# Reordering the matmuls of the state-space output: one bank at a time instead of two banks side by side

### What does this kernel compute?

```python
_, _, xr, xi = lax.associative_scan(combine, (ar, ai, bu_re, bu_im), axis=1)
y = (jnp.einsum('bsgn,gcn->bsgc', xr, c_re.astype(f32))
     - jnp.einsum('bsgn,gcn->bsgc', xi, c_im.astype(f32))).reshape(bsz, s, SSM_WIDTH)
y = y + d_skip.astype(f32) * uf
yg = jax.nn.gelu(y, approximate=False)
out = yg * jax.nn.sigmoid(yg @ w_glu.astype(f32) + b_glu.astype(f32))
```

### Which lines change?

The loop over the quarters `q`, which filled two banks together, becomes a loop over the eight banks. In a bank the three matmuls of a tile now follow each other: the 128-row one, then the two 64-row ones, which lie in the same half of the rows. Before, the eight 128-row matmuls of two banks came first, and then the sixteen 64-row ones, with the two halves in turn. Each tile now starts its own accumulation (`start=True`) and ends it; each bank is signalled after its own last matmul. The operands and the number of matmuls are the same.

```diff
-                    for q in range(4):
-                        fills = st["y"][2 * q:2 * q + 2]
-                        rs = range(4 * q, 4 * q + 4)
-                        at = lambda f, r: main.bank(f)[:, (r % 4) * P:(r % 4 + 1) * P]
-                        for two, f in enumerate(fills):
-                            main.wait_free(pe, f)
-                            for r in rs:
-                                pe.matmul(at(f, r), uT[:, 2 * r + two, :], locT[:, 2 * r + two, :], start=r == rs[0], stop=False)
-                        for r in rs:
+                    for i, f in enumerate(st["y"]):
+                        q, two = i // 2, i % 2
+                        p64 = slice(64 * two, 64 * two + 64)
+                        main.wait_free(pe, f)
+                        for r in range(4 * q, 4 * q + 4):
+                            o = main.bank(f)[:, (r % 4) * P:(r % 4 + 1) * P]
+                            pe.matmul(o, uT[:, 2 * r + two, :], locT[:, 2 * r + two, :], start=True, stop=False)
                             for j in range(2):
-                                for two, f in enumerate(fills):
-                                    p64 = slice(64 * two, 64 * two + 64)
-                                    final = r == rs[-1] and j == 1
-                                    last = pe.matmul(at(f, r), xst[j][p64, r, :], ca8[j][p64, r, :], start=False, stop=final)
-                                    if final:
-                                        main.written(last)
+                                last = pe.matmul(o, xst[j][p64, r, :], ca8[j][p64, r, :], start=False, stop=j == 1)
+                        main.written(last)
```

### Where does the old version spend its time?

One profiled execution on the slowest core, in us unless ns is written; L12 is line 12 of the kernel. 1 busy time (PEld: TensorE's weight loads), 2 busy tenths in 40 slices (PEclk: granted clock), 3 DMA queues, 4 the chain that ended last, 5 costly groups with the idle time before them and its releaser, 6 DMA issues.

```text
span 2792.7 us, 32462 instructions
## 1 busy us (share of the span) xinstructions
PE 2704.0 (97%) x12154; PEld 1515.6 (54%) x12154; DVE 1069.5 (38%) x3023; ACT 784.8 (28%) x1684; POOL 218.6 (8%) x401
## 2 busy tenths in 40 slices
PE   5999999999999999999999999999999999999999
PEld 2477544477744445466655466444564466544444
DVE  3257522199812223344410065113644364512211
ACT  3136400177711112232200066112221264121100
POOL 2000000000000000000060021020000002011000
PEclk9999999999999999999999999999999999999999
DMA  7020000012012220211010011142230103224321
GB/s 264 14 107 29 20 31 30 31 69 73 17 52 79 90 86 28 85 44 42 9 28 31 31 45 36 71 82 81 106 136 30 65 17 104 103 105 178 134 73 47
DMA packets 73019, 188.46 MB, mean 67 GB/s; under 512 B 6972, under 2 KB 9728, under 8 KB 71936
## 3 DMA queue, kind: packets, MB, share of 16 engines
q0 software_dynamic: 26656, 94.84, 10.5%
q1 hardware_dynamic: 45456, 91.16, 9.3%
q10 hardware_dynamic: 752, 0.38, 0.0%
HBM read 143.69 MB, written 43.01 MB: 67 GB/s over the span
## 4 chain that ended last, share of the span: by engine, by line
PE 92%; DVE 3%; issue 2%; ACT 2%; DMA 1%; ACTq 0%; POOL 0%; DVEq 0%
PE psum L1318 32%; PE psum L1282 13%; PE psum L1354 11%; PE psum L1366 6%; PE psum L1297 5%; PE psum L1384 5%; PE psum L1450 4%; PE psum L1381 4%; PE psum L1524 4%; PE psum L1153 1%; PE psum L1509 1%; PE psum L1529 1%; PE psum L1135 1%; PE psum L1208 1%; PE psum L1391 1%
## 5 line engine op out<-in xcount | busy, mean ns | idle before, releaser
L1318 PE MATMUL psum<-RW,hT 128*128 128x512 f32 (+2 forms) x2208 | 923.8, 573 | 7.5 <-ACT hT L2206 4.7
L1318 PEld LDWEIGHTS psum<-RW,hT 128*128 128x128 f32 x2208 | 427.0, 197 | 433.3 <-issue 411.3
L1282 PE MATMUL psum<-RW,RQ 128*128 128x512 f32 x832 | 360.9, 592 | 1.1 <-ACT RQ L2243 1.1
L1354 PE MATMUL psum<-RQ 64*128 64x256 f32 (+5 forms) x1344 | 291.7, 492 | 2.3 <-DVE small L2047 1.5
L2396 ACT ACTIVATE RP<-RP,small 128x1280 f32<-128x1280 f32 (+11 forms) x274 | 251.9, 920 | 131.0 <-DVE small L2047 127.0
L2047 DVE CUSTOM_DVE_ANT_0 RP<-psum,small 128x512 f32<-128x512 f32 (+1 forms) x382 | 201.4, 573 | 178.6 <-PE psum L1354 89.7
L1282 PEld LDWEIGHTS psum<-RW,RQ 128*128 128x128 f32 x832 | 156.3, 190 | 189.3 <-issue 189.3
L1366 PE MATMUL psum<-ident,RP 128*128 128x128 f32 x1388 | 203.7, 281 | 9.8 <-DVE RP L2060 4.6
L2408 ACT ACTIVATE RP<-psum 128x512 f32<-128x512 f32 (+1 forms) x288 | 149.9, 521 | 192.2 <-PE psum L1366 180.4
L1366 PEld LDWEIGHTS psum<-ident,RP 128*128 128x128 f32 x1388 | 149.3, 141 | 81.8 <-issue 68.0
L1354 PEld LDWEIGHTS psum<-RQ 64*128 64x128 f32 (+1 forms) x1344 | 139.2, 186 | 90.4 <-issue 48.9
(11 more groups left out here) (320 smaller groups left out, 2244.5 us busy)
## 6 DMA issues: line engine op xcount, KB each, us to landing
RW<-in_w_in SPq DMA_DIRECT2D x7, 2048.0 KB, 7.9
RW<-in_ev_w_in SPq DMA_DIRECT2D x6, 2048.0 KB, 8.0
RW<-in_od_w_ada SPq DMA_DIRECT2D x6, 2048.0 KB, 7.8
RW<-in_od_w_in SPq DMA_DIRECT2D x5, 2048.0 KB, 7.9
RQ<-in_ev_w_ada SPq DMA_DIRECT2D x4, 2048.0 KB, 21.0
RX<-in_x POOLq DMA_DIRECT2D x16, 512.0 KB, 6.0
y_even<-YR POOLq DMA_DIRECT2D x20, 256.0 KB, 2.3
RP<-y_even POOLq DMA_DIRECT2D x20, 256.0 KB, 2.9
```

The costliest lines, as they stand in the source:

```text
L1282: last = pe.matmul(main.bank(f), yT[:, kk, :], w_buf(n)[:, kk, :], start=kk == 0, stop=kk == KC - 1)
L1318: last = pe.matmul(main.bank(f)[:, 0:nc_], lhs_of(st["lhs"], j["t"], kk), w, start=kk == 0, stop=kk == kn - 1)
L1354: last = pe.matmul(main.bank(f)[:, 0:pc["w"]], q, kk[:, keys], start=i == 0, stop=i == len(u["qk"]) - 1)
```

### How fast was the old version?

| what | value |
|---|---|
| time, median of 3 runs | 2794.7 us (2794.61 to 2795.83) |
| profiled execution: its time, its span | 2794.7 us, 2792.7 us |
| TensorE busy, share of the span | 2704.0 us, 97% |
| share of TensorE in the chain that ended last | 92% |
| VectorE, ScalarE busy | 1069.5 us (38%), 784.8 us (28%) |
| granted TensorE clock, mean | 0.996 of full speed |

### Faster or slower?

The edit cost 0.68% of the run time.

The changed kernel takes 2815.3 us (median of 4 runs, 2813.3 to 2818.7), against 2795.3 us for the kernel before: a ratio of 1.0068 with a 95% interval of 1.0056 to 1.0081. By these medians it is 20.1 us slower; by the ratio it is 19.0 us, between 15.7 and 22.6. All 15 runs on record of the changed kernel lie between 2813.3 and 2818.7 us, with a median of 2814.1. The profiled execution took 2816.4 us, its span is 2814.4 us.

What follows compares the result with a forecast made beforehand. TensorE was taken to set the end; 21.5 us of single steps plus 12.2 us of changes made the loop 33.7 us instead of 15.9, 17.8 us more, giving 2812.5 us for the program, range 2803.0 to 2816.0.

Steps and rivals of the forecast that it cites:

- The bound: TensorE's gapless chain through the quarters L1487 and L1493 into projection L1450: whatever the loop gains or loses reaches the program's end.
- The lost overlap: 64-row passes in the loop, now neighbours in one half, would not overlap: 192 single steps of 0.112 us, 21.5 us.
- The price of a change: In the loop, each change between 128-row and 64-row passes costs 0.19 us; 64 instead of 8, 12.2 us.
- ScalarE: Gelus behind the loop: banks come singly and earlier, but the 7.08 us projection already hides them, so nothing is given back.
- The sum: The loop goes from 15.9 to 33.7 us, 17.8 us more; the program takes 2812.5 us.

### Why the change made the kernel slower, and where the prediction held

**Main cause.** TensorE sets the end, and the changed loop makes it run the same 192 record passes in 33.62 us instead of 15.67, 17.95 us more. Two things add up. Neighbouring passes of 64 rows now lie in the same half of the rows, and the 128 of them no longer run two at a time: 64 more steps of 0.112 us, 7.2 us. And TensorE changes between 128-row and 64-row passes 64 times instead of 8, at 0.193 us each: 56 x 0.193 = 10.8 us. Together 18.0 us. Each of the two costs appeared when it was brought in alone, as told below.

**The bound.** The prediction said that whatever the loop loses goes to the end of the program, since the chain runs through it without a gap. It held: from the projection behind the loop to the end of the span it is 349.8 us before and 350.0 us after.

**The lost overlap.** The prediction said that pairs of 64-row passes overlap only because neighbours lie in different halves, and that passes of one half step singly. The single steps held. In the kernel before with only the alternation of the halves taken away, 32 passes took 3.43 us instead of 1.99 and the loop 21.43 us instead of 15.67. In the changed kernel the passes do start one by one, 0.11 us apart. But when all passes of one half come before all of the other, some three passes overlap where the halves meet, which I had not expected; that saves 1.3 us of the loop there. In the changed kernel a 128-row matmul stands between any two halves, so there is no such seam. One thing stays open: in every run a change of half is also a change of PSUM bank, so whether two halves would overlap within one bank no run shows. Two banks alone are not enough for 128-row passes: where these alternated between two banks, four took 0.45 us, four single steps.

The Trainium skill, TensorEngine Tiling (Array Packing), section Key Properties, says that different tiles can execute weight loads and matmuls in parallel. The trace agrees, with two starts in each 0.11 us when the halves alternate.

**The price of a change.** The prediction read 0.19 us for a change from the long blocks of the kernel before and charged it 64 times. This was the riskiest step, since a cost seen beside long blocks might have been hidden in short ones. It held: the price is the same in short blocks. Taking two tiles of different halves together, with the overlap kept, made 32 changes and a loop of 20.39 us, 4.72 us more than before for 24 more changes, which gives 0.197 us. Making every matmul of the changed kernel 128 rows, which sums the state terms of both groups into each tile and so gives another output, left no change and a loop of 21.44 us instead of 33.62, which gives 0.193 us. This last kernel keeps the order, the banks and the accumulation of the changed one, so these are not what costs. The time shows at the weight loads: with 128 rows throughout they run for all of the 21.44 us, in the changed kernel they stop at each change and are busy 25.88 of 33.62 us. The Trainium skill, TensorEngine Tiling (Array Packing), section Key Properties, says that changing the tiling mode, and not just the tile, drains TensorE. The traces agree as far as the extra time goes: 0.19 us at each change of row count, none at a change of half. That the time is a drain no row shows.

**ScalarE.** The prediction said that ScalarE would get its banks singly and earlier, and that this gives nothing back. The first part missed in one word: singly, but not earlier. The timeline of ScalarE, first in the kernel before, then in the changed one:

```profile
2431.03 1.09 ACT L2486 ACTIVATE RQ<-psum 128x512 f32<-128x512 f32 x2 [1.86 <-PE psum L1493]
2435.00 1.08 ACT L2486 ACTIVATE RQ<-psum 128x512 f32<-128x512 f32 x2 [2.88 <-PE psum L1493]
```

```profile
2434.83 0.60 ACT L2480 ACTIVATE RQ<-psum 128x512 f32<-128x512 f32 x1 [2.13 <-PE psum L1488]
2439.05 0.60 ACT L2480 ACTIVATE RQ<-psum 128x512 f32<-128x512 f32 x1 [3.63 <-PE psum L1488]
...
2464.41 0.60 ACT L2480 ACTIVATE RQ<-psum 128x512 f32<-128x512 f32 x1 [3.63 <-PE psum L1488]
```

The first bank is ready 2434.83 - 2430.76 = 4.07 us behind the start of the loop; before, the first two were ready after 2431.03 - 2427.23 = 3.80 us. A bank now costs 4.23 us, where two cost 3.97. The step had no price: the last Gelu still lies under the projection of 7.08 us.

**The sum.** 33.7 us were forecast for the loop and 33.62 measured, and for its loss 17.8 and 17.95. The loop before was taken as 15.9 us and took 15.67: one of the changes counted in it lies in the projection behind it, and the same is true after, so the loss hardly feels it. For the program 2812.5 us were forecast and 2815.3 measured, within the range of 2803.0 to 2816.0 but 0.7 us below its top. Between the loop's loss and the medians' difference of 20.1 us remain 2.1 us, for which the prediction had no term; they lie within the interval of the difference (15.7 to 22.6 us). In the two profiled executions, the span grew by 3.5 us ahead of the loop, where the clock rose later at the start; the kernel before alone spread from 2795.3 to 2801.1 us on one chip. Whether the change moves the start on average stays open, but it touches no code there.

### What carries over to other kernels?

Matmuls with 64 contraction rows should alternate the two halves of the rows, here with a PSUM bank for each half, and stand in long blocks apart from 128-row matmuls. Count the changes of row count in a loop as well as the passes: here a change cost as much as 1.7 steps of a 128-column float32 pass, and more of the loss than the lost overlap. If a tile must be finished at once, finishing two tiles of opposite halves together cost 4.7 us in this loop, where finishing each alone cost 17.95 us.

### What did the runs show that was not expected?

- With the halves one behind the other, at the place where a block of one half meets a block of the other, about three passes of the two halves run side by side: 32 passes took 29 steps, in all four quarters (3.43 us each).
- Full rows were cheaper than mixed row counts: with every matmul of 128 rows the loop took 21.44 us, 12.2 us less than with 64-row matmuls between 128-row ones. That kernel sums both groups' state terms; a padding with zero rows, which would keep the output, was not run.
- The clock's rise at the start moves a profiled span by several microseconds: 16 passes took 1.85 us at a granted clock of 1.00 and 3.57 us at 0.50 in code that the change does not touch.
